# Reordering the routing stage of a mixture-of-experts kernel: gates on GpSimd, token maps between the bias sums

## The diff under test

Five things change in the routing.

1. The dense gates (`GD`) and the low part of their split (`GD3[:, :, 2, :]`) are computed by GpSimd (one product, two additions, one subtraction) and no longer by VectorE.
2. TensorE computes the expert counts before the ranks, and the product of `vdiag` before the transposes of the dense gates.
3. TensorE runs two down-bias sums, then the eight tiles of the maps with one more sum after each of the first six, then the last eight sums. Before, it ran all 16 sums first.
4. The one-hot table of blocks is split in two, one for identifiers and one for gates, and each gets a product of its own. That of the identifiers is in fp32r, that of the gates stays in f32. The gates' map moves to another PSUM bank.
5. ScalarE scales the identifiers' tables as they come, with the copies of the sums between them and the first four weight casts (`split_hi`) after the tables 4 to 7, and it loads the Silu table ahead of all this. The second part of the first gather is always taken at full size. Four semaphores are shared with others.

```diff
-            for k in range(TOPK):
-                step(nc.vector.tensor_tensor(tA[:, :, k, :], OH[:, :, k, :],
-                                             Gt[:, :, k:k + 1].broadcast_to([P, TT, E]), ALU.mult))
-            step(nc.vector.tensor_reduce(GD[:], tA.rearrange("p t k e -> p t e k"), X, ALU.add))
...
-            step(nc.vector.tensor_tensor(GD3[:, :, 2, :], GD[:], GD3[:, :, 0, :].bitcast(F), ALU.subtract))
...
+            pool.wait_ge(s_rt, RT_GT)
+            nc.gpsimd.tensor_tensor(shares[:].rearrange("p t k e -> p (t k) e"),
+                                    OH[:].rearrange("p t k e -> p (t k) e"),
+                                    Gt[:].rearrange("p t k -> p (t k)").unsqueeze(2).broadcast_to([P, TT * TOPK, E]),
+                                    ALU.mult).then_inc(s_gdp, 1)
+            pool.wait_ge(s_gdp, 1)
+            nc.gpsimd.tensor_tensor(shares[:, :, 0:2, :], shares[:, :, 0:2, :], shares[:, :, 2:4, :], ALU.add
+                                    ).then_inc(s_gdp, 1)
+            pool.wait_ge(s_gdp, 2)
+            nc.gpsimd.tensor_tensor(GD[:], shares[:, :, 0, :], shares[:, :, 1, :], ALU.add).then_inc(s_gdp, 1)
+            pool.wait_ge(s_gdp, 3)
+            pool.wait_ge(s_gx, 3)
+            nc.gpsimd.tensor_tensor(GD3[:, :, 2, :], GD[:], GD3[:, :, 0, :].bitcast(F), ALU.subtract).then_inc(s_gdp, 1)
...
+            nc.scalar.activation(smx[:, 0, 2:3], smx[:, 0, 0:1], ACT.Silu)
+            act.wait_ge(s_gdp, 3)
...
-            for c in range(4, 8):
-                split_hi(0, c, first=True)
+            base_rows(0)
+            base_rows(1)
+            row_ids(0)
+            for t in range(1, TT):
+                row_ids(t)
+                if t < 7:
+                    base_rows(1 + t)
+                if t >= 4:
+                    split_hi(0, t, first=True)
+            for n in range(TT, 2 * TT):
+                base_rows(n)
...
-            for i in range(2 * TT):
+            for i in range(2):
                 down_bias(i)
-
             for t in range(TT):
                 pe.wait_ge(s_oh, 2 * t + 2)
                 pe.wait_ge(s_small, TT // 2 + t + 1)
                 for k in range(TOPK):
-                    ins = pe.matmul(PS[:, 4, 0:2 * NB], rowhot[:, t % NTAB, k, :],
-                                    blkhot[:, t % NTAB, k].rearrange("p a b -> p (a b)"),
-                                    start=(t == 0 and k == 0), stop=(t == TT - 1 and k == TOPK - 1))
+                    where = {"start": t == 0 and k == 0, "stop": t == TT - 1 and k == TOPK - 1}
+                    pe.matmul(PS[:, 4, 0:NB], rowhot[:, t % NTAB, k, :], blkids[:, t % NTAB, k, :], **where)
+                    ins = pe.matmul(PS[:, 7, 0:NB], rowhot[:, t % NTAB, k, :].bitcast(F),
+                                    blkgates[:, t % NTAB, k, :], **where)
                 ins.then_inc(s_tm, 1)
+                if t < 6:
+                    down_bias(2 + t)
+            for i in range(TT, 2 * TT):
+                down_bias(i)
```

More of the change, by code:

```diff
@@ L60 @@
 NB = 2 * NV
-RT_GD, RT_LO, RT_VD, RT_VT, RT_TG = 9, 19, 30, 31, 65
+RT_GT, RT_VD, RT_VT, RT_TG = 4, 24, 25, 59
 LEVELS = [64, 32, 16, 8, 4, 2, 1]
@@ L179, in build @@
         tmpA = sb("tmpA", [P, TT, TOPK, E], F, 128)
-        rowhot = sb("rowhot", [P, NTAB, TOPK, P], F, 152)
-        blkhot = sb("blkhot", [P, NTAB, TOPK, 2, NB], F, 163)
+        rowhot = sb("rowhot", [P, NTAB, TOPK, P], FR, 152)
+        blkids = sb("blkids", [P, NTAB, TOPK, NB], FR, 163)
+        blkgates = sb("blkgates", [P, NTAB, TOPK, NB], F, 170)
         GD = sb("GD", [P, TT, E], F, 132)
         GD3 = sb("GD3", [P, TT, 3, E], FR, 160)
+        shares = sb("shares", [P, TT, TOPK, E], F, 177)
         GDT = sb("GDT", [3 * E, S], FR, 133)
@@ L247, in build @@
         s_ring = [sem(f"chunk_loaded{i}") for i in range(NR)]
-        s_xld = [sem(f"x_loaded{i}") for i in range(4)]
+        s_xld = [sem(f"x_then_sum_loaded{i}") for i in range(4)]
         norms = {}
@@ L292, in build @@
         s_hot, s_small = sem("picks_one_hot"), sem("small_products_by_scalar")
+        s_gdp = sem("dense_gates_by_pool")
         s_bup, s_tab, s_rmi = sem("bias_parts"), sem("tables_ready"), sem("partition_ids")
@@ L305, in build @@
         s_acc, s_six, s_ybz = sem("residual_stored"), sem("scatter_index_column"), sem("rows_zeroed")
-        s_sum = [sem(f"sum_loaded{i}") for i in range(4)]
         s_fa, s_fv, s_fr, s_fi, s_fo = (sem(n) for n in ("final_squares", "final_means", "final_roots", "final_inverses",
@@ L616, in _ @@
             wait_multiplied(sp, last_, 7)
-            sp.dma_start(fgb[:], A["final_norm_g"].partition_broadcast(P)).then_inc(s_sum[0], 16)
+            sp.dma_start(fgb[:], A["final_norm_g"].partition_broadcast(P)).then_inc(s_xld[0], 16)
             wait_multiplied(sp, last_, 11)
@@ L622, in _ @@
                 sp.dma_start(sums[i // 2][:, 2 * (i % 2):2 * (i % 2) + 2, :], rows_of_sum[:, 2 * i:2 * i + 2, :]
-                             ).then_inc(s_sum[i], 16)
+                             ).then_inc(s_xld[i], 16)
             for t in range(TT):
@@ L702, in has_tail, with gather @@
                 return pool.value_load(VT[0:1, 1, bass.ds(t, 1)], min_val=0, max_val=2)
-            def gather(t):
+            def gather(t, first=False):
                 def rows_of(b, rows):
@@ L710, in gather @@
                 rows_of(0, P)
+                if first:
+                    rows_of(1, 2 * TAIL)
+                    return
                 with pool.If(has_tail(t) >= 1):
@@ L744, in _ @@
             index_columns(0)
-            gather(0)
+            gather(0, first=True)
             nc.gpsimd.memset(yb[:], 0.0).then_inc(s_ybz, 1)
@@ L1259, in _ @@
             nc.scalar.activation(Gt[:], Gt[:], ACT.Exp).then_inc(s_gx, 1)
-            act.wait_ge(s_rt, RT_GD)
+            nc.scalar.activation(smx[:, 0, 2:3], smx[:, 0, 0:1], ACT.Silu)
+            act.wait_ge(s_gdp, 3)
             for i in range(2):
@@ L1272, in base_rows, with row_ids @@
                 nc.scalar.copy(xres[:, n // 2, 512 * (n % 2):512 * (n % 2 + 1)], PS[:, n % 4, :]).then_inc(s_bdr, 1)
[L1274 to L1279, removed]
+            def row_ids(t):
                 act.wait_ge(s_oh, 2 * t + 1)
-                nc.scalar.mul(blkhot[:, t % NTAB, :, 0, :], blkhot[:, t % NTAB, :, 0, :], pid[:, t:t + 1]
+                nc.scalar.mul(blkids[:, t % NTAB], blkids[:, t % NTAB].bitcast(F), pid[:, t:t + 1]
                               ).then_inc(s_small, 1)
@@ L1463, in _ @@
             for t in range(TT):
-                act.wait_ge(s_sum[t // 2], 32 if t < 2 else 16)
+                act.wait_ge(s_xld[t // 2], 48 if t < 2 else 32)
                 if t:
@@ L2014, in _ @@
                                          ALU.mult))
-            for k in range(TOPK):
-                step(nc.vector.tensor_tensor(tA[:, :, k, :], OH[:, :, k, :],
-                                             Gt[:, :, k:k + 1].broadcast_to([P, TT, E]), ALU.mult))
-            step(nc.vector.tensor_reduce(GD[:], tA.rearrange("p t k e -> p t e k"), X, ALU.add))
-            assert rt == RT_GD
-            dve.wait_ge(s_rk, 2)
+            assert rt == RT_GT
+            dve.wait_ge(s_rk, 1)
             pst, nvis, vend, vst, rows_end = (ex1[:, i, :] for i in range(5))
@@ L2032, in _ @@
                                                 op0=ALU.mult, op1=ALU.add))
-            dve.wait_ge(s_gx, 3)
-            step(nc.vector.tensor_tensor(GD3[:, :, 2, :], GD[:], GD3[:, :, 0, :].bitcast(F), ALU.subtract))
-            assert rt == RT_LO
             ve, vb, v2, v_edge = (vcol[:, i:i + 1] for i in range(4))
@@ L2085, in _ @@
                     dve.wait_ge(s_tm, t - NTAB + 1)
-                ids, gates = blkhot[:, t % NTAB, :, 0, :], blkhot[:, t % NTAB, :, 1, :]
+                ids, gates = blkids[:, t % NTAB], blkgates[:, t % NTAB]
                 step(nc.vector.tensor_tensor(ids, iot[:, 0:NB].unsqueeze(1).broadcast_to([P, TOPK, NB]),
                                              df[:, 1, ks].unsqueeze(2).broadcast_to([P, TOPK, NB]), ALU.is_equal))
-                nc.vector.tensor_tensor(gates, ids, Gt[:, t, :].unsqueeze(2).broadcast_to([P, TOPK, NB]), ALU.mult
+                nc.vector.tensor_tensor(gates, ids.bitcast(F), Gt[:, t, :].unsqueeze(2).broadcast_to([P, TOPK, NB]), ALU.mult
                                         ).then_inc(s_oh, 1)
@@ L2101, in _ @@
             assert rt == RT_TG, rt
-            step(nc.vector.tensor_scalar(row_gate[:], PS[:, 4, NB:2 * NB], 1.0 / ALPHA, None, ALU.mult))
+            step(nc.vector.tensor_scalar(row_gate[:], PS[:, 7, 0:NB], 1.0 / ALPHA, None, ALU.mult))
             pairs = lambda ap: ap.rearrange("p (v b) -> p v b", b=2)[:, :, 1]
@@ L2105, in _ @@
                 step(nc.vector.tensor_scalar(pairs(row_gate[TAIL * j:TAIL * (j + 1), :]),
-                                             pairs(PS[0:TAIL, 4, NB:2 * NB]), 1.0 / ALPHA, None, ALU.mult))
```

(19 more changed lines are left out.)

## What the kernel has to compute

```python
logits = (ht @ router_w + router_b).astype(jnp.float32)
top_vals, top_idx = lax.top_k(logits, TOP_K)
gates = jax.nn.softmax(top_vals, axis=-1)
...
order = jnp.argsort(flat_e, stable=True)
...
dest = pstarts[sorted_e] + rank
xs = jnp.zeros((n_rows, D), ht.dtype).at[dest].set(ht[sorted_tok])
...
    gu = xb @ w_up[e] + b_up[e]
    ...
    return hid @ w_down[e] + b_down[e]
...
out = jax.ops.segment_sum(ys[dest] * w_sorted[:, None], sorted_tok, num_segments=T)
```

## Baseline

| | |
|---|---|
| time, median of 3 runs | 2310.89 us (2310.61 to 2311.97) |
| profiled execution: time, span | 2312.33 us, 2310.6 us |
| TensorE matmul busy | 2183.5 us (95%) |
| VectorE busy | 1741.2 us (75%) |
| ScalarE busy | 1271.3 us (55%) |
| GpSimd busy | 352.1 us (15%) |
| mean granted TensorE clock | 0.972 |

### Profiler output for the unedited kernel

How to read it: one execution, slowest core, us unless ns; L and a number is a source line. 1 busy time by engine, 2 the same in 40 slices (tenths; PEclk the granted TensorE clock), 3 DMA queues, 4 the chain that set the end, 5 groups by cost and what they waited for, 6 DMA issues and landing times.

```text
span 2310.6 us, 41689 instructions
## 1 busy us (share of the span) xinstructions
PE 2183.5 (95%) x14864; PEld 1743.7 (75%) x14865; DVE 1741.2 (75%) x1956; ACT 1271.3 (55%) x1437; POOL 352.1 (15%) x311
## 2 busy tenths in 40 slices
PE   5999998799989978999999999999999999999995
PEld 4789976698866956777877777777777777877773
DVE  5599989715043276898988888888888888997785
ACT  5422265614142145667766666666666667776664
POOL 0000000020002202322211121122122113231112
PEclk7999999899999988999999999999999999999998
DMA  4211141321101036989987898789788889997777
GB/s 157 73 38 55 37 148 38 113 81 37 55 19 33 1 124 242 374 309 354 395 319 291 304 346 307 277 323 355 288 330 314 292 309 346 396 343 302 288 265 247
DMA packets 113300, 515.58 MB, mean 223 GB/s; under 512 B 11424, under 2 KB 45397, under 8 KB 63714
## 3 DMA queue, kind: packets, MB, share of 16 engines
q1 hardware_dynamic: 97810, 467.28, 52.4%
q0 software_dynamic: 13504, 44.24, 7.8%
q10 hardware_dynamic: 1904, 2.90, 0.5%
HBM read 477.12 MB, written 37.36 MB: 223 GB/s over the span
## 4 chain that ended last, share of the span: by engine, by line
PE 88%; DVE 5%; issue 3%; ACT 2%; DMA 1%; POOLq 0%; POOL 0%; DVEq 0%; SPq 0%; ACTq 0%
PE PS L2898 15%; PE PS L2899 15%; PE PS L2901 11%; PE PS L2372 10%; PE PS L2925 6%; PE PS L2785 4%; PE PS L2627 4%; PE PS L2890 4%; PE PS L2861 3%; PE PS L2411 2%; PE PS L2944 2%; PE PS L2913 1%; PE PS L2729 1%; PE PS L2698 1%; PE PS L2699 1%
## 5 line engine op out<-in xcount | busy, mean ns | idle before, releaser
L2120 DVE TENSOR_TENSOR wlo<-raw,whi 128x2048 fp32r<-128x2048 f32 x384 | 871.2, 2287 | 118.8 <-ACT whi L1289 108.7
L1289 ACT CAST whi<-raw 128x2048 fp32r<-128x2048 f32 x384 | 725.7, 1911 | 134.8 <-DMA raw<-in_exp_w_up 61.2
L2898 PE MATMUL PS<-whi,xhi 128*128 128x512 f32 x1024 | 424.6, 415 | 0.0
L2899 PE MATMUL PS<-wlo,xhi 128*128 128x512 f32 x1024 | 400.9, 392 | 0.0
L2901 PE MATMUL PS<-whi,xlo 128*128 128x512 f32 x768 | 302.4, 394 | 0.0
L2899 PEld LDWEIGHTS PS<-wlo,xhi 128*128 128x128 f32 x1024 | 193.7, 189 | 39.8
L2898 PEld LDWEIGHTS PS<-whi,xhi 128*128 128x128 f32 x1024 | 194.5, 190 | 37.8 <-DVE wlo L2120 0.8
L2898 PE MATMUL PS<-whi,hhi 128*128 128x512 f32 x512 | 205.3, 401 | 3.2 <-DVE hlo L2131 3.2
L2899 PE MATMUL PS<-wlo,hhi 128*128 128x512 f32 x512 | 200.4, 391 | 0.0
L2901 PEld LDWEIGHTS PS<-whi,xlo 128*128 128x128 f32 x768 | 144.9, 189 | 31.7
L2901 PE MATMUL PS<-whi,hlo 128*128 128x512 f32 x384 | 150.5, 392 | 0.0
(11 more groups left out here) (439 smaller groups left out, 4234.8 us busy)
## 6 DMA issues: line engine op xcount, KB each, us to landing
raw<-in_exp_w_up SPq DMA_DIRECT2D x256, 1024.0 KB, 8.1
raw<-in_exp_w_down SPq DMA_DIRECT2D x128, 1024.0 KB, 9.4
ring<-in_w_in SPq DMA_DIRECT2D x11, 1024.0 KB, 5.4
xres<-in_x SPq DMA_DIRECT2D x4, 1024.0 KB, 10.3
ring<-in_xattn_wk SPq DMA_DIRECT2D x4, 1024.0 KB, 9.0
ring<-in_xattn_wv SPq DMA_DIRECT2D x4, 1024.0 KB, 6.3
ring<-in_w_out SPq DMA_DIRECT2D x4, 1024.0 KB, 12.7
xres<-in_x SPq DMA_DIRECT2D x2, 2048.0 KB, 8.4
```

The costliest lines, as they stand in the source:

```text
L1289: nc.scalar.copy(whi[:, chunk_slot(c, NSPL), :], raw[chunk_slot(c, NRAW)][:]).then_inc(s_whi, 1)
L2120: nc.vector.tensor_tensor(wlo[:, chunk_slot(c, NSPL), :], raw[chunk_slot(c, NRAW)][:], whi[:, chunk_slot(c, NSPL), :].bitcast(F), ALU.subtract
L2898: pe.matmul(o, hi[:, k, :], wh, start=k == 0 and bias is None, stop=False)
L2899: pe.matmul(o, hi[:, k, :], wl, start=False, stop=False)
```

## Expected

The prediction took a chain through the routing as the bound: transposes about 3 us earlier by filling TensorE's idle time with sums, plus 2.5 us from full clock, for 2305.5 us, with a range of 2301.0 to 2310.0 us.

## Timing with the edit

New time over old: 1.0032, so close to no change.

The changed kernel takes 2318.88 us (2316.33 to 2322.66) and the kernel before, run beside it, 2311.76 us (2310.01 to 2313.35): a ratio of 1.0032, 95% interval 1.0023 to 1.0042. It is slower by 7 us, where 6 us faster was forecast. The profiled execution of the changed kernel took 2317.39 us, with a span of 2315.6 us.

The account below looks back on a forecast made before the run.

Parts of the forecast that it names:

- the eight sums with their last copy end at nearly the same time: Behind the maps: the eight moved sums (8.7 us) end at 891.8, gathered rows land at 891; transposes start about 3 us earlier.
- at about 882, 1 us later where ScalarE's casts hold up the last tables: End of the maps on TensorE: first table at about 861, then eight maps of some 1.5 us and six sums between.
- TensorE has then been busy up to them, so the transposes should take 1 us: Transposes of the gathered rows on TensorE: 1 us and not 1.97, with the first matmuls behind them at full clock.
- the 2.5 us counted here: Transposes and first matmuls at full clock: a gain of up to 3 us, of which 2.5 was counted.
- shift as a whole: The visits behind the first matmuls: bound by TensorE, so they move as a whole with the earlier start.
- Half of the 4 us taken off VectorE lost to GpSimd again: VectorE ahead of the tables: they could start 4 us earlier, with half of that expected to be lost beside GpSimd's operations.
- one and a half times 2.33 us: GpSimd's incoming chain in the routing: the size of an earlier 2.33 us operation and a half more.
- The strongest way to the other side: GpSimd blocks VectorE, TensorE's clock drops, maps end no earlier, sums behind them delay the transposes by 1.3 us: 2312 us.

## Afterwards

### Why the prediction was wrong

The changed kernel was forecast to take 2305.5 us, 6 us less than before; it took 2318.88 us, 7 us more (ratio 1.0032, interval 1.0023 to 1.0042). Places below are counted from the first routing step, VectorE's subtraction into `Gt`, and "the transposes" are TensorE's transposes of the gathered rows, with which the visits begin.

**The main cause is the new order of the down-bias sums, the maps and ScalarE's casts.** The kernel before, with that order and nothing else of the change, took 2317.91 us against 2312.59 us beside it (ratio 1.0019, interval 1.0009 to 1.0029), and its transposes started 55.74 us after the first routing step and not 50.51: 1.6 us of this are a later end of the maps, 3.7 a longer stretch behind it. After the whole change they start at 55.62. The other way round, a kernel with all 16 sums ahead of the maps, the transposes of the gates ahead of the product of `vdiag` and the first gather at the needed size, but the gates on GpSimd and the fp32r product kept, took 2309.48 us (ratio 0.9992, interval 0.9982 to 1.0001). With the new order put into that one it took 2317.86 us. The other parts aren't free, though: with all 16 sums put back in front and nothing else undone, the kernel took 2317.39 us (2311.90 to 2319.67), with the transposes at 52.96 us. There the product of `vdiag`, ahead of the transposes of the gates, let the first sum start 2.1 us later than in the kernel of 2309.48 us, and the gather was at full size. The forecast had no price for either. The costs of the parts therefore don't add up, and putting the order back alone gave back 1.5 us of the 7.

**The step that failed: "the eight sums with their last copy end at nearly the same time" as the gather lands, 8 to 9 us behind the last map.** The forecast laid 8.7 us of TensorE's work into 8.0 us of TensorE's idle time, with 0.1 us left for the last copy and nothing for what TensorE does between the sums and the transposes. From the last map to the transposes it was 12.66 us in the trace: 9.78 us to the end of the last sum (the first of the eight at half clock), 0.63 us for ScalarE's copy, and 2.25 us until the transposes, in which TensorE loads two registers. Before, those loads stood behind the last map in the program and so within the wait for the gather. The gather itself landed later too, 11.3 us behind the last map and not 7.9, because transfers of weights and residual rows that the new order had delayed ran beside it and because it was always taken at full size: its second part landed 3.81 us after its start in the kernel before, 5.37 us at full size without those transfers, 6.33 us at the needed size beside them, and 7.24 us after the change, with both. Each of the two links hid the other: without those transfers beside the gather the transposes moved by 0.2 us, with the register loads moved forward by 0.6 us, with both gone and the gather at the needed size by 1.9 us (2315.01 us). Eight sums and one copy then still took 10.7 us, where the old order needed 8.0.

**The maps "at about 882, 1 us later where ScalarE's casts hold up the last tables": the casts were mis-sized, and the clock was left out.** The terms that the forecast names, eight maps of 1.5 us and six sums of 1.09 us behind a first table at 861, add up to 879.5; it doesn't name the 2 us from the first table to the first map. The maps were forecast to end 38 to 39 us after the first routing step, and ended at 42.96. With the casts moved behind ScalarE's last copy they ended at 39.60: the casts cost 3.4 us and not 1. The wait of TensorE that the sums were to fill was not free on ScalarE. In the kernel before, the four casts stood in it for more than half of their time, as this row of ScalarE's timeline shows:

```profile
883.40 7.28 ACT L1289 CAST whi<-raw 128x2048 fp32r<-128x2048 f32 x4
```

They start 3.3 us before the last map's end and end at 890.68, before the gather lands at 894.64. Pushed forward between the tables, they let TensorE wait 0.70, 0.18 and 1.39 us for tables. TensorE also waited 2.85 us for the first table and did the first maps at half clock, 0.72 us for a pair of gate products that takes 0.43 us at full clock (granted clock 0.50 from 842 to 866.5 us, 1.00 from 867.5 to 876 us). That this accounts for the rest of the difference isn't shown.

**"TensorE has then been busy up to them, so the transposes should take 1 us": they took 1.97 us, as before.** TensorE stood still for 2.87 us in front of them. The first expert products ran at half clock as well, so the 2.5 us counted here never came. With the register loads moved forward, nothing beside the gather and the gather at the needed size they started 0.1 us behind the last copy; then they did take 1.07 us, the granted clock was 1.00 from 901.2 to 909 us, and the first expert product came 3.59 us after their start and not 4.50. Even so no 2.5 us show: later in the visit TensorE waited for VectorE, 1.37 us where the kernel before has no such wait, and 4.37 us where it waited 3.58. From the transposes to the end of the span it was 1416.6 us, against 1415.9 in the kernel before. So in this run the visits did not shift as a whole, and what the clock gave did not reach the end; why VectorE was late there isn't shown.

**Half of the 4 us taken off VectorE lost to GpSimd again: right in kind and too mild.** GpSimd's chain was forecast at one and a half times 2.33 us; its four operations took 4.68 us. Three of VectorE's operations took 1.83, 1.12 and 0.62 us where 0.18, 0.18 and 0.23 us is their time before the change, and each ended within 0.1 us of one of GpSimd's. That is 3.0 us of the 4.1 us saved, and the tables started 1.2 us earlier (17.31 us after the first step, 18.53 before). The Trainium skill, "SBUF — State Buffer", section "SBUF: two separate sides", says that the pair of ports that VectorE and GpSimd share is locked for a whole instruction and that the other engine blocks; it says so of VectorE's operations in a two-port mode or with two inputs in SBUF. The rows agree on the blocking: an operation of 0.18 us ran 1.83 us beside GpSimd's product of 1.91 us. In which mode it ran no row shows.

The strongest way to the other side that the forecast named, 2312 us, was right that the maps end no earlier (42.96 against 42.53) and that the sums hold up the transposes, and had far too small a size for the second: 1.3 us, where the transposes came 5.1 us later. What stays open is the last 1.3 us of the 6.4 us that the trace after shows from the first routing step to its end. From the start of the transposes to the end the traces range from 1415.4 to 1417.7 us (1415.9 before, 1417.2 after), without a pattern that follows an edit; only the kernel with the casts behind ScalarE's last copy lies outside, at 1419.5 us.

### What to carry to other kernels

An engine's idle time is a gap on one engine: before work is moved into it, list what the other engines do in it (here ScalarE's 7.28 us of casts, TensorE's register loads, a gather's transfer), because all of it has to go somewhere and can come back on the path. Sum the whole chain from the last producer to the first consumer, with copies, register loads and transfers, and not the moved work alone. When two links end within a microsecond of each other, taking away one can show next to nothing (here 0.2 and 0.6 us, and 1.9 together with a smaller gather); take both away before calling either harmless.

### What the runs showed of the hardware that was not expected

With the same 16 sums in a row ahead of the maps, TensorE reached its full clock at very different distances from its start. With the gates' transposes first it began at 854.27 us, and the pair of residual products of a sum took 1.02 us from 858.97 us on; with the product of `vdiag` first it began at 856.02 us, and the pair took that only from 865.81 us on. The granted clock from 860 to 865 us was 1.00 in the first and 0.50 in the second, though TensorE was busy all through those 5 us in both. The maps ended 4.5 us later in the second (43.48 against 38.98 us after the first routing step). Of these, 2.1 us are the later first sum (11.94 against 9.80 us) and 2.4 us what the longer stretch at half clock added. That the start 1.6 us later (8.80 against 7.21 us after the step) is what held the clock down isn't shown: there is one trace of each kernel, and that of the second is of the slowest of ten executions that differ by 7.8 us.

Within the maps the granted clock fell after short waits: a pair of gate products took 0.43 us up to 884 us and 0.72 us from 884.37 us on, behind waits of 0.70, 0.18 and 1.39 us for tables. The granted clock was 1.00 from 882 to 884.3 us and 0.50 from 884.4 to 887.4 us.

The split of the maps' product into fp32r identifiers and f32 gates paid little: the eight maps in a row took 11.3 us (879.39 to 890.70 us, with all sums put in front of them) and 12.27 us as one f32 product before.
